# Moving the product of the bias table among the warm-up products of TensorE, its operands first on ScalarE's queue

## The chip, the cores and the metric

The kernel runs on one core of a Trainium2 chip. The time is the device time of one execution in microseconds (us). Three runs of the kernel before took 1035.45, 1034.45 and 1034.37 us; their median is 1034.45 us.

The core has five engines, each of which works through its own list of instructions: TensorE (PE; its weight loads are shown apart as PEld), VectorE (DVE), ScalarE (ACT), GpSimd (POOL) and SyncE (SP, here only issuing DMAs). They wait for each other by semaphores. Sixteen DMA engines carry the transfers, whoever issues them.

## What is computed

One layer of a decoder trunk over 256 positions of width 2048. `h = rmsnorm(x)` is projected to 18512 columns, which three branches share: a causal spatial gating (A), a short gated convolution (B) and a sparse attention (C). Their gated sum goes through one more projection and is added to `x`; a last RMSNorm follows. All inputs and weights are float32. The change touches the bias of branch C:

```python
q, k, v = ...                                   # 8 heads of 128
score = sum_h w[t,h] * relu(iq[t,h] . ik[s])    # 16 index heads of 64
idx = top_k(score, 64)
dist = t - idx
bias = rel_bias[t5_bucket(dist)]                # rel_bias: 32 buckets x 8 heads
logits = q . k_sel * 128 ** -0.5 + bias
```

The bias depends only on the distance between query and key, so a table of 8 heads x 384 distances holds it all. The kernel makes the table as one product: `rel_bias` (32 x 8) against a constant one-hot matrix `buckets` (32 x 384).

## The kernel before

**Products.** Every weight matrix is read in pieces of 256 rows x 512 columns ("subs", 512 KB each) into a ring of four slots (`raw`). For each sub ScalarE rounds the weights to fp32r (`wh`, line 542), VectorE takes the rest (`wl = raw - wh`, line 808), and TensorE adds three products (`hh*wh`, `hh*wl`, `hl*wh`, lines 1263 to 1265) for two tiles of 128 positions and two blocks of 128 rows: 12 matmuls of 512 columns. SP reloads a slot when `wl` of that slot has been made, and ScalarE rounds into a slot when TensorE has used it up (`sub_used`), so the order is set by semaphores that count subs.

**Start.** SP issues the first eight pairs of row blocks (`started`: activations and weights side by side) in eleven transfers, lines 341 and 343, then `w_in`. TensorE meanwhile runs eight products of zeros (`blank`, line 1278, `WARM_UP = 8`), each of which stands in the trace as two matmuls. ScalarE loads its table and takes one square root (line 555), then waits for the first transfer and rounds the first weights (line 566). `early_product` (lines 1288, 1292 and 1296) does the first subs as their operands come.

**Order of the first stages.** After two chunks of `C_Z` (16 subs) come the 16 subs of the index queries, `queries_product(c, g)`, c = 0 and 1, in the first eight of which the index keys are mixed (lines 1329, 1330, 1347, 1348). After sub g = 2 of c = 1 stands `bias_rows()`: the product of the bias table into PSUM bank 5 (line 1317). ScalarE copies the table from PSUM (line 622) in its step c = 3, g = 4. Then follow eight chunks with the index scores (`index_chunk`), and the rest of the projections.

**GpSimd's list** in that time: wait for all of `x`; issue `rel_bias`, `buckets` and three small operands (lines 397 to 401); mask the gating weights (line 403); wait for the index keys; store and reload the index weights (`iw_away`, `head_w`, lines 407 and 409); wait for the table; store it to DRAM (line 412), wait for that, and load it back in four skewed transfers as `bias` (line 415, 256 KB each). The bias is used much later, when the masked bias is made for the attention.

**Memory that is shared.** `onehot`, `rel_b` and `table` lie in `early`, where later chunks write; ScalarE waits for `table_stored` after the first index chunk for that reason. `squared` (the squares of x, line 579) lies in `keep[:, 0, 8 * N:16 * N]`, the place of `bias` as well; `queries` lie in `keep[:, 1]` from `12 * N` on.

Of the kernel before, what the change touches and what calls it, by code (L numbers as in the profile page):

```python
# [22 lines left out]
P = 128  # L23
SEQ = 256
D = 2048
T = SEQ // P
# [3 lines left out]
HEADS = 8  # L30
# [3 lines left out]
BUCKETS = 32  # L34
MAX_DISTANCE = 128
TAPS = 3
TURN = 32
QUARTERS = P // TURN
SKEW = 3 * P
# [4 lines left out]
WARM_UP = 8  # L44
# [3 lines left out]
N = 512  # L48
# [47 lines left out]
def trunk(nc, x, norm_g, w_in, a_ws, a_b, b_conv, p_a, p_b, p_c, w_o, rel_bias, final_g,  # L96
          buckets, started, keys, out):
    table_dram = nc.dram_tensor("bias_table", (HEADS, SKEW), F32).ap()
# [11 lines left out]
    with ExitStack() as ctx:  # L110
# [3 lines left out]
        def sem(name):  # L114
            return ctx.enter_context(nc.semaphore(name))
# [100 lines left out]
        one_root = early[:, 1, 10 * N + 1:10 * N + 2]  # L216
        blank = early[:, 1, 11 * N:11 * N + P]

        onehot = early[0:BUCKETS, 0, 2560:2560 + SKEW]
        rel_b = early[0:BUCKETS, 0, 3072:3072 + HEADS]  # L220
        table = early[0:HEADS, 0, 3584:3584 + SKEW]
        bias = keep[:, 0, 8 * N:12 * N].rearrange("p (h s) -> p h s", h=HEADS)
        bias_m = keep[:, 0, 12 * N:18 * N].rearrange("p (h s) -> p h s", h=HEADS)

# [45 lines left out]

        start_loaded = [sem(f"start_loaded{i}") for i in range(SUB + FINE)]
        xn_loaded = [sem(f"xn_loaded{i}") for i in range(2 * T)]
        ident_ready, small_loaded = sem("ident_ready"), sem("small_loaded")
        raw_loaded = [sem(f"raw_loaded{s}") for s in range(RING)]
        high_split = sem("high_split")
        low_split = sem("low_split")
# [113 lines left out]
        def _(pool):  # L390
# [3 lines left out]
                               pattern=[[-1, P]], channel_multiplier=1).then_inc(ident_ready, 1)  # L394
            for i in range(2 * T):
                pool.wait_ge(xn_loaded[i], 32)
            pool.dma_start(rel_b, rel_bias).then_inc(small_loaded, 16)
            pool.dma_start(onehot, buckets).then_inc(small_loaded, 16)
            pool.dma_start(ab_t[:], a_b).then_inc(small_loaded, 16)
            pool.dma_start(conv_t[:].rearrange("p r k -> p (r k)"), b_conv).then_inc(small_loaded, 16)  # L400
            pool.dma_start(ws_t[:].rearrange("p g t -> p (g t)"), a_ws).then_inc(small_loaded, 16)
            pool.wait_ge(small_loaded, 16 * 5)
            pool.affine_select(out=ws_t[:], in_=ws_t[:], compare_op=ALU.is_ge, fill=0.0, base=0,
                               pattern=[[0, KW], [1, P]], channel_multiplier=-1).then_inc(ws_masked, 1)

            pool.wait_ge(keys_summed, 2)
            pool.dma_start(iw_away, keys_sum[IDX_DIM:]).then_inc(iw_stored, 16)
            pool.wait_ge(iw_stored, 16)
            pool.dma_start(head_w, bass.AP(iw_away.tensor, LATE, [[0, P], [SEQ, IDX_HEADS], [1, IQW]])).then_inc(iw_landed, 16)

            pool.wait_ge(table_ready, 1)
            pool.dma_start(table_dram, table).then_inc(table_stored, 16)
            pool.wait_ge(table_stored, 16)
            for i in range(QUARTERS):
                pool.dma_start(bias[i * TURN:(i + 1) * TURN],
                               bass.AP(table_dram.tensor, P - TURN - i * TURN, [[1, TURN], [SKEW, HEADS], [1, SEQ]])).then_inc(bias_loaded, 16)

            def spill(src, away, spilled):

# [118 lines left out]
        def _(act):  # L538
# [10 lines left out]
            def move(q, dst):  # L549

                act.wait_ge(tile0_done, q + 1)
                act.activation(dst, acc[0], ACT.Copy, scale=inv[:, 0:1]).then_inc(evac[0], 1)

            act.wait_ge(const_ready, 1)
            act.activation(one_root, one, ACT.Sqrt)
            act.wait_ge(start_loaded[0], 16)
# [49 lines left out]
            for c in range(4):  # L606
                for g in range(0 if c else RING, SUB):
                    if (c, g) in ((1, 4), (1, 6), (2, 1), (2, 3)):
                        square(2 * (c - 1) + (g - 1) // 2 - (c == 1))
                    if c == 1 and g == 2:  # L610
                        act.wait_ge(keys_loaded, 16)
                        act.wait_ge(low_split, SUB)
                        act.copy(keys_wh, keys_raw).then_inc(keys_high, 1)
                    if c == 2 and g == 5:
                        act.wait_ge(var_done, 1)
                        act.activation(root, var, ACT.Sqrt).then_inc(root_done, 1)
                    if c == 3 and g == 0:
                        act.wait_ge(keys_done, 1)
                        act.copy(keys_low, bank[5][0:KEYS, SEQ:]).then_inc(keys_copied, 1)
                    if c == 3 and g == 4:  # L620
                        act.wait_ge(table_done, 1)
                        act.copy(table, bank[5][0:HEADS, 0:SKEW]).then_inc(table_ready, 1)
                    if c == 3 and g == 5:
                        high_queries(0)
                    if g == SUB - 1 and c < 2:
                        move_out(c)
                    if g == SUB - 1 and c >= 2:
                        for b in range(IQB):
                            copy_low(c - 2, b)
                    n = SUB * c + g + RING  # L630
                    act.wait_ge(sub_used, n - RING + 1)
                    split(n, n % RING, n // RING)
# [15 lines left out]
                    split_ahead(SUB2, c, SUB, g)  # L648

            index_chunk(0)  # L650
            act.wait_ge(table_stored, 16)
            with act.Fori(1, KW - 1) as c:
                index_chunk(c)
            index_chunk(KW - 1, True)
# [149 lines left out]
        def _(dve):  # L804
# [68 lines left out]

            def sum_queries(c, b):

                dve.wait_ge(iq_copied, IQB * c + b + 1)
                dve.tensor_tensor(reversed_quarters(queries(IQB * c + b)), iq_bank(c, b)[:, 0:IQW].rearrange("p (a b) -> p a b", b=TURN),
                                  low_queries(b).rearrange("p (a b) -> p a b", b=TURN), ALU.add).then_inc(iq_summed, 1)
# [370 lines left out]
        def _(pe):  # L1249
# [25 lines left out]


            for i in range(WARM_UP):
                pe.matmul(bank[4][:, 0:P], blank, blank, start=True, stop=True)
            def early_product(k0, count, slot, wait):

# [29 lines left out]
            for g in range(SUB):  # L1310
                product(SUB + g, g % RING, g, g == SUB - 1, hh, hl, KS * g, CH1 + 1, free=evac)

            def bias_rows():

                pe.wait_ge(small_loaded, 16 * 5)
                pe.wait_ge(keys_summed, 2)
                pe.matmul(bank[5][0:HEADS, 0:SKEW], rel_b, onehot, start=True, stop=True).then_inc(table_done, 1)

            def free_bank(c, b):

                if c and b >= 1:
# [10 lines left out]
            def queries_product(c, g):  # L1332

                n = SUB * (2 + c) + g
                if c == g == 0:
                    pe.wait_ge(keys_split, 1)
                pe.wait_ge(low_split, n + 1)
                w_h, w_l = (w[:, g % RING].rearrange("p (k c) -> p k c", k=KS) for w in (wh, wl))
                for b in range(IQB):
                    if g == 0:  # L1340
                        free_bank(c, b)
                    both = iq_bank(c, b)[:, 0:2 * IQW].rearrange("p (a q) -> p a q", a=2)
                    cols = slice(b * P, (b + 1) * P)
                    for j in range(KS):
                        k = KS * g + j
                        if k < KD - 1:
                            pe.matmul(both, w_h[:, j, cols], hx[:, :, k, LATE:], start=k == 0, stop=False)  # L1347
                            mm = pe.matmul(both[:, 0], w_l[:, j, cols], hh[:, k, LATE:], start=False, stop=False)  # L1348
                            if c == 0 and j == 0:
                                here = KS * g + b // 2  # L1350
                                key = keys_product(here, b % 2 == (here < KD - 1))
                                if g == SUB - 1 and b == IQB - 1:
                                    key.then_inc(keys_done, 1)
                        else:
                            pe.matmul(both[:, 0], w_l[:, j, cols], hh[:, k, LATE:], start=False, stop=False)
                            mm = pe.matmul(both, w_h[:, j, cols], hx[:, :, k, LATE:], start=False, stop=True)
                    if g == SUB - 1 and b < IQB - 1:
                        mm.then_inc(iq_done, 1)
                mm.then_inc(sub_used, 1)

            for c in range(2):
                for g in range(SUB):
                    queries_product(c, g)
                    if c == 1 and g == 2:
                        bias_rows()

            def index(i):

                pe.wait_ge(iq_low, i + 1)
                if first_visit(i) >= 1:  # L1370
                    pe.wait_ge(rel_ready, 2 * i)
                else:
                    pe.wait_ge(ik_ready, 4)
                    pe.wait_ge(table_ready, 1)
                    pe.wait_ge(iq_summed, IQB)
                for t, b in enumerate((3, 5)):
                    here, late = slice(t * P, (t + 1) * P), P if t else LATE
                    into = bank[b][:, 0:2 * (SEQ - late)].rearrange("p (h q) -> p h q", h=2)
                    pe.matmul(into, ik_h[:, here], iq_s[:, :, late:], start=True, stop=False)  # L1379
                    mm = pe.matmul(into, ik_l[:, here], iq_s[:, :, late:], start=False, stop=True)  # L1380
                mm.then_inc(index_done, 1)
# [195 lines left out]
```

## Time and profile before

| | |
|---|---|
| runs (us) | 1035.45, 1034.45, 1034.37 |
| median (us) | 1034.45 |
| profiled execution, its own time (us) | 1035.85 |
| its span, first to last instruction (us) | 1034.1 |
| PE busy | 1024.5 us, 99% |
| PEld busy | 856.2 us, 83% |
| DVE busy | 641.4 us, 62% |
| ACT busy | 486.7 us, 47% |
| POOL busy | 160.8 us, 16% |
| mean granted clock of TensorE | 0.998 |

The page of the profile gives busy times by engine, the chain of work that ended last (followed back from the last instruction, at each step to what released it), and groups of instructions by line. The times in the rows are microseconds from the start of the span, except means and durations that are marked as ns. Matmuls are pipelined: one that lasts 0.39 us can start 0.23 us after the one before. A count such as x4 says that a row holds so many instructions.

### The profile page before, as it was taken

Reading aid. Unit: us, or ns where it says so; the run is one execution under the profiler, and the core shown is the slowest. Engines: PE = TensorE matmul, PEld = TensorE weight load, DVE = VectorE, ACT = ScalarE, POOL = GpSimd, SP = SyncE. Lnnn points to the kernel's source line nnn. Section 1 sums busy time; section 2 is a strip of 40 time slices with the busy share of each in tenths; the row PEclk is TensorE's granted clock in tenths of the full one; section 3 lists DMA queues with packets and bytes.
Section 4 is the critical chain, followed back from the end, with each engine's and each line's share of the span. In section 5 each row is a group of like instructions: output and inputs, shape, how many; then the busy total and the mean of one; then the engine's idle time right before and its main releaser. Section 6 shows DMA issues by size and latency. Waiting matters only on the chain.

```text
span 1034.1 us, 13608 instructions
## 1 busy us (share of the span) xinstructions
PE 1024.5 (99%) x4693; PEld 856.2 (83%) x4693; DVE 641.4 (62%) x819; ACT 486.7 (47%) x572; POOL 160.8 (16%) x232
## 2 busy tenths in 40 slices
PE   9999999999999999999999999999999999999996
PEld 7898888888888888888888888888888888888885
DVE  7556655555676546566666676666666577676555
ACT  7554444444544444444444544444446545544453
POOL 0001000000106000123233231223220010111003
PEclk9999999999999999999999999999999999999999
DMA  8969766666666666877777687888877566788653
GB/s 329 312 204 283 224 184 190 193 185 186 180 203 187 200 188 172 252 223 221 222 219 223 193 258 207 224 241 245 256 227 214 198 201 221 235 270 260 216 189 137
DMA packets 111065, 226.76 MB, mean 219 GB/s; under 512 B 9240, under 2 KB 9552, under 8 KB 110640
## 3 DMA queue, kind: packets, MB, share of 16 engines
q1 hardware_dynamic: 102080, 202.80, 64.4%
q0 software_dynamic: 8800, 23.18, 7.9%
q8 instruction: 22, 0.36, 0.1%
q10 hardware_dynamic: 144, 0.26, 0.1%
q14 instruction: 19, 0.16, 0.0%
HBM read 214.12 MB, written 12.09 MB: 219 GB/s over the span
## 4 chain that ended last, share of the span: by engine, by line
PE 97%; DMA 1%; DVE 1%; ACT 0%; SPq 0%; issue 0%; DVEq 0%; ACTq 0%
PE psum L1263 30%; PE psum L1264 30%; PE psum L1265 30%; PE psum L1347 2%; PE psum L1348 1%; DMA early<-started 1%; PE psum L1292 0%; PE psum L1330 0%; PE psum L1296 0%; PE psum L1430 0%; SPq L341 0%; PE psum L1288 0%; PE psum L1380 0%; PE psum L1379 0%; PE psum L1329 0%; PE psum L1420 0%
## 5 line engine op out<-in xcount | busy, mean ns | idle before, releaser
L808 DVE TENSOR_TENSOR wl<-raw,wh 128x1024 fp32r<-128x1024 f32 x360 | 442.3, 1230 | 358.9 <-ACT wh L542 357.6
L542 ACT CAST wh<-raw 128x1024 fp32r<-128x1024 f32 x360 | 379.1, 1054 | 512.1 <-PE psum L1265 484.3
L1263 PE MATMUL psum<-wh,hx 128*128 128x512 f32 x1180 | 461.2, 391 | 0.0
L1264 PE MATMUL psum<-wl,hx 128*128 128x512 f32 x1180 | 459.3, 389 | 0.0
L1265 PE MATMUL psum<-wh,hx 128*128 128x512 f32 x1180 | 459.3, 389 | 0.0
L1265 PEld LDWEIGHTS psum<-wh,hx 128*128 128x128 f32 x1180 | 221.5, 188 | 46.5
L1263 PEld LDWEIGHTS psum<-wh,hx 128*128 128x128 f32 x1180 | 221.6, 188 | 45.4
L1264 PEld LDWEIGHTS psum<-wl,hx 128*128 128x128 f32 x1180 | 221.6, 188 | 45.2
L1263 PE MATMUL psum<-wh,yh 128*128 128x512 f32 x192 | 74.7, 389 | 0.0
L1264 PE MATMUL psum<-wl,yh 128*128 128x512 f32 x192 | 74.7, 389 | 0.0
L1265 PE MATMUL psum<-wh,yl 128*128 128x512 f32 x192 | 74.7, 389 | 0.0
L1265 PEld LDWEIGHTS psum<-wh,yl 128*128 128x128 f32 x192 | 36.0, 188 | 7.5
L452 POOL TENSOR_SCALAR_AFFINE_SELECT keep<-keep 32x128 f32<-32x128 f32 x16 | 8.1, 507 | 219.5 <-ACT keep L645 170.7
L1264 PEld LDWEIGHTS psum<-wl,yh 128*128 128x128 f32 x192 | 36.0, 188 | 7.5
L1263 PEld LDWEIGHTS psum<-wh,yh 128*128 128x128 f32 x192 | 36.0, 188 | 7.4
L422 POOL DMA_DIRECT2D qk_away<-keep x32 | 20.7, 653 | 110.7 <-DVE keep L1011 105.0
L1347 PE MATMUL psum<-hx,wh 128*128 128x384 f32 x120 | 36.2, 353 | 0.0
L422 POOL DMA_DIRECT2D merged_away<-ws_t x16 | 12.6, 793 | 138.2 <-DVE ws_t L1127 138.2
L422 POOL DMA_DIRECT2D cg_away<-early x32 | 20.7, 654 | 85.7 <-DVE early L1067 85.7
L1348 PE MATMUL psum<-hx,wl 128*128 128x192 f32 x120 | 30.1, 251 | 0.0
L422 POOL DMA_DIRECT2D prob_away<-keep x32 | 19.8, 626 | 60.8 <-DVE keep L1023 60.5
L1348 PEld LDWEIGHTS psum<-hx,wl 128*128 128x128 f32 x120 | 22.8, 190 | 0.7
(190 smaller groups left out, 593.9 us busy)
## 6 DMA issues: line engine op xcount, KB each, us to landing
raw<-w_in SPq DMA_DIRECT2D x280, 512.0 KB, 3.9
raw<-w_o SPq DMA_DIRECT2D x32, 512.0 KB, 3.8
raw<-p_c SPq DMA_DIRECT2D x16, 512.0 KB, 4.2
raw<-p_a SPq DMA_DIRECT2D x16, 512.0 KB, 4.4
raw<-p_b SPq DMA_DIRECT2D x16, 512.0 KB, 4.7
early<-started SPq DMA_DIRECT2D x5, 768.0 KB, 11.0
keep<-x SPq DMA_DIRECT2D x8, 256.0 KB, 4.5
qk_away<-keep POOLq DMA_DIRECT2D x32, 64.0 KB, 3.1
```

The source lines that it names most:

```text
L422: pool.dma_start(bass.AP(away.tensor, i * TURN, [[P, TURN], [TURN * P, count * QUARTERS], [1, TURN]]), src[i * TURN:(i + 1) * TURN].rearra ...
L452: pool.affine_select(out=here, in_=here, compare_op=ALU.is_ge, fill=NEG, base=(i + 1) * TURN - 1, pattern=[[-1, P]], channel_multiplier=-1 ...
L542: act.copy(wh[:, slot, 0:width], raw[:, slot, 0:width]).then_inc(high_split, 1)
L808: dve.tensor_tensor(wl[:, slot, 0:width], raw[:, slot, 0:width], wh[:, slot, 0:width].bitcast(F32), ALU.subtract).then_inc(low_split, 1)
L1263: pe.matmul(into, h, w_h[:, j], start=start, stop=False)
L1264: pe.matmul(into, h, w_l[:, j], start=False, stop=False)
L1265: mm = pe.matmul(into, l, w_h[:, j], start=False, stop=stop)
L1347: pe.matmul(both, w_h[:, j, cols], hx[:, :, k, LATE:], start=k == 0, stop=False)
L1348: mm = pe.matmul(both[:, 0], w_l[:, j, cols], hh[:, k, LATE:], start=False, stop=False)
```

## The change

The product leaves `queries_product` and stands in front of the last of the eight warm-up products, with a wait of its own. Its two operands leave GpSimd's list and are issued first of all on ScalarE's queue, with a semaphore of their own, `buckets_loaded`. Operands and table lie in `keep[:, 1]` from `12 * N` on, where the index queries come later; VectorE therefore waits for `table_stored` before it writes the first of these, and ScalarE's wait after the first index chunk is gone. ScalarE copies the table at its step c = 0, g = 6. TensorE's wait for the copy moves from the first index product to the first query product. On GpSimd's list the store of the table and the four loads of `bias` come in front of the wait for the index keys, with a wait for the squares.

```diff
-        onehot = early[0:BUCKETS, 0, 2560:2560 + SKEW]
-        rel_b = early[0:BUCKETS, 0, 3072:3072 + HEADS]
-        table = early[0:HEADS, 0, 3584:3584 + SKEW]
+        onehot = keep[0:BUCKETS, 1, 12 * N:12 * N + SKEW]
+        rel_b = keep[0:BUCKETS, 1, 13 * N:13 * N + HEADS]
+        table = keep[0:HEADS, 1, 14 * N:14 * N + SKEW]
...
             for i in range(2 * T):
                 pool.wait_ge(xn_loaded[i], 32)
-            pool.dma_start(rel_b, rel_bias).then_inc(small_loaded, 16)
-            pool.dma_start(onehot, buckets).then_inc(small_loaded, 16)
...
-            pool.wait_ge(small_loaded, 16 * 5)
+            pool.wait_ge(small_loaded, 16 * 3)
...
+            pool.wait_ge(table_ready, 1)
+            pool.dma_start(table_dram, table).then_inc(table_stored, 16)
+            pool.wait_ge(table_stored, 16)
+            pool.wait_ge(sq_done, 2 * T)
+            for i in range(QUARTERS):
+                pool.dma_start(bias[i * TURN:(i + 1) * TURN],
...
             pool.wait_ge(keys_summed, 2)
             pool.dma_start(iw_away, keys_sum[IDX_DIM:]).then_inc(iw_stored, 16)
...
-            pool.wait_ge(table_ready, 1)
-            pool.dma_start(table_dram, table).then_inc(table_stored, 16)
-            pool.wait_ge(table_stored, 16)
-            for i in range(QUARTERS):
...
+            act.dma_start(rel_b, rel_bias).then_inc(buckets_loaded, 16)
+            act.dma_start(onehot, buckets).then_inc(buckets_loaded, 16)
             act.wait_ge(const_ready, 1)
             act.activation(one_root, one, ACT.Sqrt)
...
-                    if c == 3 and g == 4:
+                    if c == 0 and g == 6:
                         act.wait_ge(table_done, 1)
                         act.copy(table, bank[5][0:HEADS, 0:SKEW]).then_inc(table_ready, 1)
...
-            act.wait_ge(table_stored, 16)
...
+                if c == b == 0:
+                    dve.wait_ge(table_stored, 16)
                 dve.wait_ge(iq_copied, IQB * c + b + 1)
...
             for i in range(WARM_UP):
+                if i == WARM_UP - 1:
+                    pe.wait_ge(buckets_loaded, 32)
+                    pe.matmul(bank[5][0:HEADS, 0:SKEW], rel_b, onehot, start=True, stop=True).then_inc(table_done, 1)
                 pe.matmul(bank[4][:, 0:P], blank, blank, start=True, stop=True)
...
-            def bias_rows():
-
-                pe.wait_ge(small_loaded, 16 * 5)
-                pe.wait_ge(keys_summed, 2)
-                pe.matmul(bank[5][0:HEADS, 0:SKEW], rel_b, onehot, start=True, stop=True).then_inc(table_done, 1)
...
                 if c == g == 0:
                     pe.wait_ge(keys_split, 1)
+                    pe.wait_ge(table_ready, 1)
...
-                    if c == 1 and g == 2:
-                        bias_rows()
...
-                    pe.wait_ge(table_ready, 1)
                     pe.wait_ge(iq_summed, IQB)
```

## Rows read from the trace of the kernel before

**Rows 1.** The page: shares by engine of the chain that ended last

```profile
PE 97%; DMA 1%; DVE 1%; ACT 0%; SPq 0%; issue 0%; DVEq 0%; ACTq 0%
```

**Rows 2.** Timeline, PE around line 1317: start, length (us), engine, line, out<-in

```profile
79.91 0.81 PE L1317 MATMUL psum<-early 32*8 32x384 f32 x2
80.65 0.44 PE L1347 MATMUL psum<-hx,wh 128*128 128x384 f32 x1
```

**Rows 3.** Timeline, ACT from 77 to 85 us: in brackets the idle time before

```profile
77.75 1.05 ACT L542 CAST wh<-raw 128x1024 fp32r<-128x1024 f32 x1 [1.22 <-PE psum L1348]
80.02 1.05 ACT L542 CAST wh<-raw 128x1024 fp32r<-128x1024 f32 x1 [1.22 <-PE psum L1348]
83.21 1.05 ACT L542 CAST wh<-raw 128x1024 fp32r<-128x1024 f32 x1 [2.14 <-PE psum L1348]
84.16 0.46 ACT L622 COPY early<-psum 8x384 f32<-8x384 f32 x1
```

**Rows 4.** Chain that ended last in order of time, the start: start, length, what

```profile
3.86 8.18 DMA early<-started
...
13.94 1.24 DVE wl L842
15.22 1.20 PE psum L1292 x4
```

**Rows 5.** Timeline, PE from 4.29 to 5.3 us

```profile
4.29 0.63 PE L1278 MATMUL psum<-early 128*128 128x128 f32 x2
4.50 0.42 PE L1278 MATMUL psum<-early 128*128 128x128 f32 x1
5.16 0.73 PE L1288 MATMUL psum<-wh,hx 128*128 128x512 f32 x2 [0.23 <-ACT wh L566]
```

**Rows 6.** Stretches: length, PE busy (matmuls), granted clock, DMA share, GB/s

```profile
1.14:4.93 3.79, 3.78 (x16) 1.00 0.81 250
...
5.16:15.22 10.06, 10.00 (x40) 1.00 1.02 395
15.22:25.49 10.27, 10.27 (x45) 1.00 0.90 335
70.00:100.00 30.00, 30.00 (x189) 1.00 0.85 255
```

**Rows 7.** Timeline, ACT at the start

```profile
0.82 1.28 ACT L555 ACT_TABLE_LOAD   x1 [0.82 <-PEq L1557]
...
4.48 0.62 ACT L566 CAST wh<-keep 128x512 fp32r<-128x512 f32 x1 [2.16 <-DMA keep<-started]
```

**Rows 8.** Lines that issue DMAs: ns min/median/max of one issue, first and last start

```profile
L341 SPq DMA_DIRECT2D keep<-started x2: 398/412/425, 0.8 to 1.3; - x2
L801 ACTq DMA_DIRECT2D out<-keep x1: 994/994/994, 1030.1 to 1030.1; - x1
```

**Rows 9.** DMA issues by line: KB each, median us from issue to landing

```profile
early<-started SPq DMA_DIRECT2D x4, 384.0 KB, 6.3
...
keep<-started SPq DMA_DIRECT2D x1, 392.0 KB, 3.6
...
early<-buckets POOLq DMA_DIRECT2D x1, 48.0 KB, 3.3
```

**Rows 10.** Timelines of ACT, POOL and DVE, 25 to 95 us

```profile
25.53 1.05 ACT L542 CAST wh<-raw 128x1024 fp32r<-128x1024 f32 x1 [1.67 <-PE psum L1296]
60.59 0.18 ACT L579 ACTIVATION_READ_ACCUMULATOR keep<-keep 128x1 f32 x1
55.86 1.09 POOL L403 TENSOR_SCALAR_AFFINE_SELECT ws_t<-ws_t 128x1024 f32<-128x1024 f32 x1 [3.42 <-DMA ws_t<-a_ws]
84.92 0.53 POOL L412 DMA_DIRECT2D bias_table<-early  x1 [1.52 <-ACT early L622]
94.37 2.36 POOL L415 DMA_DIRECT2D keep<-bias_table  x4 [8.93 <-DMA bias_table<-early]
72.50 0.88 DVE L877 TENSOR_TENSOR keep<-psum,keep 128x192 f32<-128x192 f32 x3
```

More of the change, by code:

```diff
@@ L272, in trunk @@
         xn_loaded = [sem(f"xn_loaded{i}") for i in range(2 * T)]
-        ident_ready, small_loaded = sem("ident_ready"), sem("small_loaded")
+        ident_ready, small_loaded, buckets_loaded = sem("ident_ready"), sem("small_loaded"), sem("buckets_loaded")
         raw_loaded = [sem(f"raw_loaded{s}") for s in range(RING)]
@@ L401, in _ @@
             pool.dma_start(ws_t[:].rearrange("p g t -> p (g t)"), a_ws).then_inc(small_loaded, 16)
-            pool.wait_ge(small_loaded, 16 * 5)
+            pool.wait_ge(small_loaded, 16 * 3)
             pool.affine_select(out=ws_t[:], in_=ws_t[:], compare_op=ALU.is_ge, fill=0.0, base=0,
                                pattern=[[0, KW], [1, P]], channel_multiplier=-1).then_inc(ws_masked, 1)
+            pool.wait_ge(table_ready, 1)
[4 more added lines that the diff above has]
+                pool.dma_start(bias[i * TURN:(i + 1) * TURN],
+                               bass.AP(table_dram.tensor, P - TURN - i * TURN, [[1, TURN], [SKEW, HEADS], [1, SEQ]])).then_inc(bias_loaded, 16)
             pool.wait_ge(keys_summed, 2)
@@ L409, in _ @@
             pool.dma_start(head_w, bass.AP(iw_away.tensor, LATE, [[0, P], [SEQ, IDX_HEADS], [1, IQW]])).then_inc(iw_landed, 16)
-            pool.wait_ge(table_ready, 1)
-            pool.dma_start(table_dram, table).then_inc(table_stored, 16)
-            pool.wait_ge(table_stored, 16)
-            for i in range(QUARTERS):
-                pool.dma_start(bias[i * TURN:(i + 1) * TURN],
-                               bass.AP(table_dram.tensor, P - TURN - i * TURN, [[1, TURN], [SKEW, HEADS], [1, SEQ]])).then_inc(bias_loaded, 16)
             def spill(src, away, spilled):
```

## The prediction

> **What bounds the kernel now.** I read the chain that ended last first: 97% of it is TensorE [rows 1]. So an instruction taken from TensorE's list shortens the time by what it holds up, unless TensorE then waits for something else. Next, the chain in order of time, to see where TensorE is not yet the bound: up to 15.22 us it runs through the start transfers, which occupy 8.18 us of it, and through ScalarE's and VectorE's rounding; from the matmul at 15.22 us on it is TensorE [rows 4]. The stretches say the same: 40 matmuls in the 10.06 us before that point, 45 in the 10.27 us after it, and 30.00 of 30.00 us busy from 70 to 100 us, where the bias product stands [rows 6]. So there are two questions: what the product costs at 80 us, where nothing hides it, and what it costs in front of 5.16 us, where the start transfers may.
>
> **What is removed.** The two matmuls of the bias product begin at 79.91 us, and the next query product at 80.65 us [rows 2]; around them stand small gaps. The whole cost is read best from the beat of that stage. ScalarE's roundings, released by TensorE's use of a sub, start at 77.75, 80.02 and 83.21 us: 2.27 us apart without the bias product and 3.19 us with it [rows 3]. The difference, 0.92 us, is the gain if TensorE is the bound before and after; the bound on the other side is the 0.74 us between the two starts. I take 0.92.
>
> **What is added at the start, on TensorE.** The warm-up is 16 matmuls between 1.14 and 4.93 us [rows 6], and the first weight product starts at 5.16 us, 0.23 us after the engine fell idle [rows 5]. Seven of eight products are over when the fifteenth matmul would start, at 4.29 us. From there on the list is: wait for the operands, two bias matmuls, the last warm-up product, the first weight product.
>
> How long the bias product takes here is not how long it takes at 80 us. There two of 384 columns last 0.81 us [rows 2], one of them some 0.48, so one follows the other by 0.33 us: 0.86 ns a column. The warm-up's matmuls of 128 columns, float32 as well, follow each other by 4.50 - 4.29 = 0.21 us [rows 5]: 1.64 ns a column, about twice as much. The profile gives the granted clock as 1.00 in both stretches [rows 6], so by that row alone it would be one level, 2.4 GHz; by the spacing the warm-up runs at the lower one, 1.2 GHz. The nearest row is the warm-up, since the product stands in it, so I price it by 1.64 ns: 384 x 1.64 = 0.63 us for one, 1.26 us for two, and 0.42 us for the last warm-up product. By the other level they would be 0.66 and some 0.21 us.
>
> The Trainium skill bears on this: TensorE: Matmul & The Clock Gate, Part 1, says that the lower level is the state of an idle array and that activity lifts it. By that rule the price at the start is the dearer one, as the spacing says and the clock row does not; by the clock row the first weight product would start at 4.70 + 0.66 + 0.21 = 5.57 us, within the spare time worked out below, and the sum would be -0.92 + 0.2 = -0.72 us instead of -0.63.
>
> **When the operands are there.** ScalarE issues two transfers from 0.82 us on. One issue takes 0.41 us on SP at the same time, but 0.99 us in the only row that ScalarE's queue has, where SP issues beside it [rows 8]. So the second begins between 1.23 and 1.81 us. The same 48 KB took 3.3 us from issue to landing on GpSimd's queue; the first start transfer, 392 KB, takes 3.6 us; later ones, with others in front of them, 6.3 us [rows 9]. That gives landings from 4.5 us (1.23 + 3.3) to 8.1 us (1.81 + 6.3). I take 4.7 us: the same transfer, and an issue near SP's. A landing before 4.29 us would leave the start of the product where TensorE's list puts it.
>
> So: 4.70 + 1.26 + 0.42 = 6.38 us for the first weight product, 1.22 us later than now. Does that reach the end? Between 5.16 and 15.22 us TensorE has 40 matmuls; at the rate after that, 10.27 / 45 = 0.228 us, they need 9.12 us, so 0.94 us of these 10.06 are waits for operands that a later start uses up. What is over is 1.22 - 0.94 = 0.28, say 0.29 us with rounding. Thus 4.41 us is the landing up to which the start costs nothing on TensorE, and beyond it a us costs a us.
>
> **What is added at the start, elsewhere.** The two transfers are 49 KB, in a stretch in which the DMA engines carry 395 GB/s at a share of 1.02 [rows 6]: 0.12 us for the bytes, and an estimate of 0.2 us with 32 short rows of `rel_bias`; 0 if they fall where the engines are not full (a share of 0.81 from 1.14 to 4.93 us). This moves the operand at 15.22 us, not TensorE's list, so it stands beside the 0.29 and the larger one counts: 0.29 us. On ScalarE the issues push the table load back; 0.8 to 2.0 us of issue stand against 2.16 us in which it waits for the first transfer anyway [rows 7]. Cost nothing, but with two issues of 0.99 us only 0.2 us of that cover is left; without it the first rounding and all behind it would start later, one us for one.
>
> **What moves later.** ScalarE's copy of the table (0.46 us [rows 3]) now stands before the rounding at 25.53 us, in front of which the engine idles 1.67 us [rows 10]; hidden. TensorE's wait for the copy at the first query product, near 50 us, is long met, and the wait in front of the first index product goes without effect. GpSimd issues the store of the table after its masking, at about 57 us instead of 84.92, and the four loads of `bias` after the squares, from about 61 us instead of 94.37 [rows 10]. VectorE's new wait stands at 72.50 us, in front of the query sums and, behind them, the roundings of all later subs; the store has then had some 15 us, against 9.4 us in the busiest stretch (84.92 to 94.37). Cost nothing. The loads, 1 MB, run beside the weights 33 us earlier; TensorE was busy throughout from 70 to 100 us [rows 6], into which the loads of now fall, so I count nothing at the new place and nothing gained at the old one; a wait there would cost its length. Two fewer issues in front of GpSimd's small operands change nothing that is waited for.
>
> **Sum.** -0.92 + 0.29 = -0.63 us: the profiled execution of span 1034.1 and own time 1035.85 us would have 1033.5 and 1035.2. That execution is 1.4 us above the median of the runs, which all the rest refers to: 1034.45 - 0.63 = 1033.8 us. Its own range, from the free start (-0.92, 1033.5) to a landing at 5.1 us (-0.92 + 0.69 = -0.23, 1034.2).
>
> **Rivals.**
> - *The operands land late (slower).* The first eleven transfers keep the DMA engines at a share of 1.02 [rows 6], and the small ones must get between them. What speaks for it: start transfers issued from 1.7 us on take 6.3 us [rows 9]. Against: the transfer on another queue took 3.3 us beside the weights. TensorE stands still at the wait with all weight products behind it. From a landing at 5.3 us on the change loses (4.41 + 0.92); at 8.1 us it costs 8.1 - 4.41 = 3.7 us, so +2.8 us, 1037.2 us. Chance 0.11. The Trainium skill (DMA: Bandwidth & Descriptors, Issuing engines are not separate DMA queues) says that transfers of all issuers run on the same 16 engines and interleave: by it another queue buys no lane of its own, but no place at the end either, which is what 3.3 us shows.
> - *The gain isn't there.* The 0.92 us at 80 us are partly a wait for rounded weights that falls elsewhere once the product is gone. Against it: ScalarE, which rounds first, idles 1.22 us per sub there [rows 3], so the rounded weights come ahead of TensorE. Then the sum is 0 to +0.3: 1034.6 us. Chance 0.06.
> - *The pause cools the array.* If the wait for the operands leaves the array at the level of the warm-up for the first weight products, these take twice 0.228 us. For all 40 that is +9.1 - 0.94 - 0.92 = +7.3 us, 1041.7 us; for the first ten it disappears in the spare time. For it: the warm-up is cut at 4.29 us. Against: it is a pause of half a us behind three us of products. Chance 0.03.
>
> **How the numbers follow.** The forecast has 0.80. The range from 1033.0 to 1035.4 us takes it in with the scatter of single runs (1 us between the three), the second rival, and the first up to a landing at 6.3 us. A measurement here tells from no change only what exceeds 0.2%, 2.07 us. No case gains that; I leave 0.03 for what I did not see. Slower by that much is a landing after 7.4 us, half of the first rival, and most of the third: 0.09. The rest, 0.88, is within it.
>
> **What would show it.** In the changed kernel: the beat of the roundings near 80 us is 2.27 us throughout; the bias matmuls stand between 4.3 and 6 us, 0.6 us apart rather than 0.33; the first weight product starts near 6.4 us; the matmul after VectorE's line 842, now at 15.22 us, at about 15.5; ScalarE still idles before its first rounding; no matmul waits between 60 and 100 us. A first weight product after 7.3 us, or idle time of TensorE behind 16 us, would prove me wrong.

## The result, and the profile after

Over 22 runs each the changed kernel has a median of 1037.53 us (1034.29 to 1038.88), the kernel before 1035.45 us (1034.37 to 1037.51): ratio 1.0016, 95% interval 1.001 to 1.0022. By the ratio the change made the kernel slower by about 1.7 us (1.0 to 2.3), by the medians by 2.1 us, where 0.63 us less was forecast; the measured time lies above the range of 1033.0 to 1035.4 us. Some of that distance is the starting point: the three runs that the forecast was taken from have a median of 1034.45 us, 1.0 us below that of the 22. Three of the 22 runs, at 1034.29, 1034.62 and 1034.62 us, lie 0.8 to 1.2 us below the kernel before, which is the forecast or better; the next stands at 1036.29 us.

The first trace of the changed kernel has a span of 1035.6 us and an own time of 1037.29 us. Its chain is TensorE's almost from the start (the page, shares by engine; compare [rows 1]):

```profile
PE 98%; DVE 1%; DMA 0%; ACT 0%; issue 0%; ACTq 0%; DVEq 0%
```

TensorE at the start, which answers to [rows 5] (start, length, line, out<-in, count, idle before):

```profile
1.14 3.36 PE L1284 MATMUL psum<-early 128*128 128x128 f32 x14 [1.14 <-DVE early L822]
5.01 1.44 PE L1283 MATMUL psum<-keep 32*8 32x384 f32 x2 [0.52 <-DMA keep<-buckets]
6.39 0.80 PE L1284 MATMUL psum<-early 128*128 128x128 f32 x2
6.84 1.20 PE L1294 MATMUL psum<-wh,hx 128*128 128x512 f32 x2
7.84 1.05 PE L1298 MATMUL psum<-wl,hx 128*128 128x512 f32 x2
8.69 1.05 PE L1302 MATMUL psum<-wh,hx 128*128 128x512 f32 x2
9.54 0.85 PE L1294 MATMUL psum<-wh,hx 128*128 128x512 f32 x2
10.23 0.62 PE L1298 MATMUL psum<-wl,hx 128*128 128x512 f32 x2
```

The distance from one start to the next isn't printed and has to be worked out: from one pair of weight matmuls to the next it is 0.85 us at 7.84 and 8.69 us, and 0.46 us from 10.23 us on. So the array runs at the lower level, 1.2 GHz, until about 9.9 us, although the granted clock of every stretch reads 1.00. One matmul of 512 columns lasts 0.63 us at the lower level and 0.39 us at the higher, which is how the rise from the lower to the higher level is read below.

ScalarE, answering to [rows 7], and then to [rows 10] and [rows 3]:

```profile
0.83 0.42 ACTq L554 DMA_DIRECT2D keep<-rel_bias  x1
1.28 0.44 ACTq L555 DMA_DIRECT2D keep<-buckets  x1
...
4.36 0.62 ACT L568 CAST wh<-keep 128x512 fp32r<-128x512 f32 x1 [1.11 <-DMA keep<-started]
...
27.68 1.05 ACT L542 CAST wh<-raw 128x1024 fp32r<-128x1024 f32 x1 [1.30 <-PE psum L1302]
...
77.63 1.05 ACT L542 CAST wh<-raw 128x1024 fp32r<-128x1024 f32 x1 [0.72 <-PE psum L1349]
79.90 1.05 ACT L542 CAST wh<-raw 128x1024 fp32r<-128x1024 f32 x1 [1.22 <-PE psum L1349]
82.18 1.05 ACT L542 CAST wh<-raw 128x1024 fp32r<-128x1024 f32 x1 [1.22 <-PE psum L1349]
```

The rounding that started at 25.53 us before starts at 27.68: 2.15 us lost in the start. The beat near 80 us is 2.27 and 2.28 us, with no 3.19: 0.92 us gained there. The last rounding of a weight, in the kernel before and in the changed one:

```profile
1014.80 1.06 ACT L542 CAST wh<-raw 128x1024 fp32r<-128x1024 f32 x1 [1.67 <-PE psum L1265]
```

```profile
1016.08 1.06 ACT L542 CAST wh<-raw 128x1024 fp32r<-128x1024 f32 x1 [1.67 <-PE psum L1268]
```

So 1.28 us of loss are left there, and the tail behind it adds 0.2. GpSimd's moved transfers hold nothing up:

```profile
59.14 0.52 POOL L406 DMA_DIRECT2D bias_table<-keep  x1
63.55 2.36 POOL L410 DMA_DIRECT2D keep<-bias_table  x4 [3.89 <-ACT keep L581]
```

### The profile page after: what moved, and what is told of

Same layout as the page of the kernel before. It is cut to its first block, busy times and chain, and to the rows that moved or that the text cites. A ratio compares the mean times of both kernels' runs of the same rounds, so it can differ in the third digit from the quotient of the medians.

```text
span 1035.6 us, 13608 instructions
## 1 busy us (share of the span) xinstructions
PE 1025.6 (99%) x4693; PEld 857.5 (83%) x4693; DVE 641.3 (62%) x819; ACT 486.9 (47%) x572; POOL 159.4 (15%) x230
## 4 chain that ended last, share of the span: by engine, by line
PE 98%; DVE 1%; DMA 0%; ACT 0%; issue 0%; ACTq 0%; DVEq 0%
PE psum L1267 30%; PE psum L1266 30%; PE psum L1268 30%; PE psum L1348 2%; PE psum L1349 1%; PE psum L1294 1%; PE psum L1298 1%; PE psum L1302 1%; PE psum L1330 0%; DMA keep<-buckets 0%; PE psum L1428 0%; PE psum L1378 0%; PE psum L1377 0%; PE psum L1329 0%; PE psum L1418 0%
```

## Experiments

Times are medians; ratios are to the kernel before, run on the same chip in between. The kernels are named by their edit.

**Four kernels that move pause and product apart** (11 or 12 runs each; the kernel before 1035.47 us, 35 runs).

*Zeros, no wait:*

```diff
-                    pe.wait_ge(buckets_loaded, 32)
-                    pe.matmul(bank[5][0:HEADS, 0:SKEW], rel_b, onehot, ...)
+                    pe.wait_ge(blank_ready, 2)
+                    pe.matmul(bank[5][0:HEADS, 0:SKEW], blank[0:BUCKETS, 0:HEADS], zeros, ...)
```

> The bias product stands in front of the last warm-up product as in the changed kernel, but multiplies zeros that VectorE has set, and waits for no transfer (the bias is left out of the result). Theory 1 (the pause of TensorE while it waits for the operands keeps the array at its lower clock until about 9.7 us): no pause here, the first weight product starts near 6.0 us and follows at 0.23 us per matmul of 512 columns; 0.9 us below the kernel before. Theory 2 (the 32 x 8 product itself, 1.4 us with little of the array in use, does it): the first weight products are 0.43 us apart until some 9 us, as in the changed kernel; 0.3 to 1.0 us above the kernel before. Theory 3 (where the clock rises is chance from run to run and not due to the change): neither the product nor the pause matters, about 0.9 us below.

Measured: 1036.21 us (1034.06 to 1038.41), ratio 1.0006 (0.9998 to 1.0015). In its first trace the clock rose at 5 us, while the product ran; by itself that favours theory 1 or 3, but the runs lie up to 4.35 us apart and their median isn't below the kernel before.

*The wait alone in the warm-up, the product behind the first pair of weight matmuls:*

```diff
                 if i == WARM_UP - 1:
                     pe.wait_ge(buckets_loaded, 32)
-                    pe.matmul(bank[5][0:HEADS, 0:SKEW], rel_b, onehot, ...)
...
+                if k0 == 0:
+                    pe.wait_ge(buckets_loaded, 32)
+                    pe.matmul(bank[5][0:HEADS, 0:SKEW], rel_b, onehot, ...)
                 pe.wait_ge(*low)
```

> Only the wait for the operands stands in front of the last warm-up product; the bias product itself comes behind the first pair of weight matmuls. Theory 1: TensorE pauses about 0.5 us, the first weight product starts near 5.5 us and the first weight matmuls are 0.43 us apart until some 9 us; 1 to 2 us above the kernel before. Theory 2: no slow weight matmuls; 0.6 to 0.9 us below the kernel before. Theory 3: 0.6 to 0.9 us below.

Measured: 1036.64 us, ratio 1.0015 (1.0002 to 1.0027), in two groups: seven runs from 1034.42 to 1036.69 us and five from 1038.84 to 1040.43. Its trace is of the first group (1035.19 us). The warm-up matmul before the pause is at the lower level (0.42 us), the one behind it at the higher, as is the bias product (0.48 us per matmul), so here the clock rose although TensorE paused:

```profile
4.07 0.42 PE L1283 MATMUL psum<-early 128*128 128x128 f32 x1
5.07 0.38 PE L1283 MATMUL psum<-early 128*128 128x128 f32 x1 [0.58 <-DMA keep<-buckets]
```

*The product behind the first pair, no wait in the warm-up* (the second part of the edit above alone):

> The warm-up is as in the kernel before, without wait or product; the bias product with its wait comes behind the first pair of weight matmuls, where the spare 0.94 us in front of 15.22 us covers it. Theories 1 and 2: the clock rises near 5 us as before, the product takes some 0.7 us there, and the time is 0.7 to 0.9 us below the kernel before. Theory 3: the same on the average, with as wide a spread as the changed kernel has.

Measured: 1036.14 us (1034.76 to 1037.03), ratio 1.0002 (0.9993 to 1.001). A miss for theories 1 and 2: not faster than before, though in its trace the last rounding of a weight starts at 1013.79 us, 1.0 us earlier than in the kernel before.

*Ten warm-up products:*

```diff
-WARM_UP = 8
+WARM_UP = 10
```

> The changed kernel with ten warm-up products instead of eight: nine of them last until about 5.0 us, when the operands are there, so that there is no pause; the real bias product then stands in front of the tenth. Theory 1: the clock rises near 5 us, the first weight product starts near 6.2 us; 0.6 to 0.9 us below the kernel before. Theory 2: the product, 1.3 us at the lower clock, comes in the way of the rise as in the changed kernel; the first weight matmuls are 0.43 us apart, 1 to 1.7 us above the kernel before. Theory 3: 0.6 us below.

Measured: 1035.34 us, ratio 0.9998 (0.9989 to 1.0006); nine runs up to 1035.92 us, two at 1037.5. The trace is one of these two: no pause before the product, and yet slow weight matmuls until 10.2 us.

```profile
5.28 1.44 PE L1283 MATMUL psum<-keep 32*8 32x384 f32 x2
...
9.81 0.85 PE L1294 MATMUL psum<-wh,hx 128*128 128x512 f32 x2
10.50 0.40 PE L1298 MATMUL psum<-wl,hx 128*128 128x512 f32 x1
```

So a pause is not needed for a late rise. No theory fitted all four kernels: executions of one kernel lay 2.3 to 6 us apart.

**Second and third traces of unchanged kernels**, to see how the rise of the clock differs from execution to execution.

> The kernel before, unchanged, for a second trace of its start. Theory A (the point at which the clock rises differs from execution to execution; the spare time in front of 15.22 us hides that in the kernel before, and a kernel that has spent this time on the bias product pays for it): the 0.43 us spacing of the first weight matmuls may last to some point between 5 and 8 us, and yet the matmul behind VectorE's first long rounding (now 15.22 us) starts less than 0.5 us later. Theory B (the clock rises near 5 us in every execution of this kernel, and the missing gain of the kernel with the product behind the first pair is lost later): it rises near 5 us again.

> The kernel before, for a third trace of its start. Theory A (the rise of the clock differs from execution to execution, and the spare time hides it): a rise between 5 and 8 us, the start of the stage behind 15 us less than 0.5 us later whatever it is. Theory B (always near 5 us): near 5 us.

Measured: 1035.87 and 1035.6 us. The clock rises between 6.6 and 7.0 us in one and near 7.1 us in the other, not near 5 us as in the first trace. TensorE of these two, single matmuls, and the first rounding behind the start:

```profile
6.14 0.63 PE L1292 MATMUL psum<-wl,hx 128*128 128x512 f32 x1
6.97 0.40 PE L1296 MATMUL psum<-wh,hx 128*128 128x512 f32 x1
...
25.32 1.05 ACT L542 CAST wh<-raw 128x1024 fp32r<-128x1024 f32 x1 [1.66 <-PE psum L1296]
```

```profile
5.77 0.63 PE L1292 MATMUL psum<-wl,hx 128*128 128x512 f32 x1
7.05 0.47 PE L1296 MATMUL psum<-wh,hx 128*128 128x512 f32 x1
...
25.36 1.05 ACT L542 CAST wh<-raw 128x1024 fp32r<-128x1024 f32 x1 [1.66 <-PE psum L1296]
```

The rounding at 25.53 us in the first trace starts at 25.32 and 25.36 us in these. So in the kernel before the spare time swallows a rise that is 2 us later. Theory A holds for this kernel, theory B doesn't.

> The changed kernel, unchanged, for a second trace. If product and pause keep the clock low in most executions: slow weight matmuls until 8 to 11 us again, and about 1037.5 us. If the first trace was an unlucky draw: rise near 5 us and about 1034.5 us.

> The changed kernel, for a third trace: slow weight matmuls until 8 to 11 us and about 1037.5 us if product and pause hold the clock back; near 5 us and 1034.5 us otherwise.

Measured: 1037.13 us with a rise near 9.9 us again, and 1035.05 us with an early rise. The second of these, where the last warm-up matmul before the pause lasts 0.27 us instead of 0.42 and the bias matmuls 0.48 us each instead of 0.80:

```profile
4.02 0.27 PE L1284 MATMUL psum<-early 128*128 128x128 f32 x1
5.06 0.48 PE L1283 MATMUL psum<-keep 32*8 32x384 f32 x1 [0.76 <-DMA keep<-buckets]
...
6.82 0.39 PE L1298 MATMUL psum<-wl,hx 128*128 128x512 f32 x1
```

Its pause is the longest of the three, 0.76 us against 0.52 and 0.3, and it is the execution that gained: its last rounding starts at 1013.81 us, 0.99 us before that of the kernel before (1014.80). But its clock had risen at 4.0 us, before the pause began, so it doesn't tell what a pause does to a clock that hasn't risen.

> The kernel with the product behind the first pair of weight matmuls, unchanged, for a second trace. Theory A: the rise lies anywhere from 5 to 8 us; each slow matmul in front of it delays the first sub behind the start by 0.2 us, and the span is longer by as much. Theory B: rise near 5 us, first stage as in its first trace, and where the time is above 1035.1 us the difference stands behind 100 us.

> The kernel with the product behind the first pair of weight matmuls, for a third trace. Theory A: rise between 5 and 8 us, and a later rise shifts all behind by 0.2 us per slow matmul. Theory B: rise near 5 us.

Measured: 1035.88 and 1035.34 us; rise by 5.1 and near 6 us, the rounding behind the start at 25.38 and 25.70 us.

> The kernel with the product of zeros and no wait, unchanged, for a second trace. If the 32 x 8 product alone can hold the rise back: slow weight matmuls until 8 us or more in some executions, this one perhaps. If only the pause can: rise before 8 us.

> The kernel with ten warm-up products, for a second trace. No pause stands in it, so if only the pause holds the clock back, the rise lies before 8 us this time; if the product alone can, a rise at 8 us or later may come again.

Measured: 1037.01 and 1037.34 us, both with a late rise and no pause. The kernel with zeros (the second bias matmul, then weight matmuls):

```profile
5.02 0.84 PE L1286 MATMUL psum<-early 32*8 32x384 f32 x1
...
9.80 0.58 PE L1301 MATMUL psum<-wl,hx 128*128 128x512 f32 x1
10.45 0.39 PE L1305 MATMUL psum<-wh,hx 128*128 128x512 f32 x1
```

**Size of the product, the gain alone, and two other places** (11 runs each; the kernel before 1035.31 us, 33 runs).

*Zeros of full width* (edit to the kernel with zeros):

```diff
-                    pe.matmul(bank[5][0:HEADS, 0:SKEW], blank[0:BUCKETS, 0:HEADS], zeros, ...)
+                    pe.matmul(bank[5][:, 0:SKEW], blank, zeros, ...)
```

> As the kernel with the product of zeros and no wait, but the product in the warm-up has 128 rows and 128 columns of weights instead of 32 and 8, over the same 384 columns (the bias is left out of the result). Theory A1 (a narrow product of 1.3 us holds the clock's rise back): here the rise comes by 8 us in all or nearly all executions, and the median is 0.3 to 0.9 us below that of the kernel with the narrow product, at 1035.4 us or less. Rival (any foreign product, or the later start of the weight products, does it): as with the narrow product, about 1036.2 us and a rise near 10 us in most.

Measured: 1035.34 us (1034.21 to 1036.37), ratio 0.9997 (0.9988 to 1.0006): 0.03 us above its kernel before, where the narrow product stood 0.74 above, and no run above 1036.4. The product runs at the lower level here too, for about as long as the narrow one (1.28 us against 1.38 from its first matmul to the next instruction's), and the clock rises near 7.1 us:

```profile
4.92 0.85 PE L1286 MATMUL psum<-early 128*128 128x384 f32 x1
...
6.85 0.53 PE L1301 MATMUL psum<-wl,hx 128*128 128x512 f32 x1
7.46 0.39 PE L1305 MATMUL psum<-wh,hx 128*128 128x512 f32 x1
```

*No product* (the product and its wait taken out; ScalarE copies `zeros` instead of bank 5):

> The changed kernel without any bias product and without a wait of TensorE for its operands; ScalarE copies zeros into the table (the bias is left out of the result). This measures the term of the prediction for the place at 80 us alone: 0.92 us below the kernel before on both theories. If it is not below, something else in the change (transfers on ScalarE's queue, GpSimd's new order) costs about as much.

Measured: 1034.45 us, 0.86 below the kernel before; ratio 0.9993 (0.9984 to 1.0002), as expected, with an interval that just takes in 1. So the transfers on ScalarE's queue and GpSimd's new order cost nothing that shows.

*The product in front of the fourth sub:*

```diff
             for g in range(FINE, SUB):
+                if g == FINE:
+                    pe.wait_ge(buckets_loaded, 32)
+                    pe.matmul(bank[5][0:HEADS, 0:SKEW], rel_b, onehot, ...)
```

> The bias product stands in front of the fourth sub of the start, near 13.4 us, where the clock has risen by all traces so far and TensorE still waits twice for operands (0.1 and 0.35 us in the first trace of the kernel before). Theory A: product 0.66 us at the higher clock plus gaps, 0.45 us of it in those waits where the clock rose early and none where it rose late; 0.1 to 0.5 us below the kernel before and a spread no wider than that of the kernel before. Theory B (later stalls eat the gain): no better than the kernel before.

Measured: 1035.52 us (1034.44 to 1036.81), ratio 1.0 (0.9991 to 1.0009). No gain can be told. In its trace the clock rose near 7 us, and the product pushes the rounding behind the start to 26.35 us, 0.82 later than in the first trace of the kernel before and 1.0 later than in the two with a rise near 7 us: with such a rise nothing is spare.

```profile
14.40 0.81 PE L1310 MATMUL psum<-keep 32*8 32x384 f32 x2
...
26.35 1.06 ACT L542 CAST wh<-raw 128x1024 fp32r<-128x1024 f32 x1 [1.30 <-PE psum L1299]
```

*The product behind the first pair once more:*

> The kernel with the product behind the first pair of weight matmuls once more, on the same chip as the kernel without product. Theory A: it stands between the kernel before and the kernel without product, 0.3 to 0.8 us above the latter, since late rises are paid in full. Theory B: its distance to the kernel without product is nil and both are no faster than before.

Measured: 1035.38 us (1034.33 to 1038.93), ratio 1.0006 (0.9997 to 1.0015), 0.93 above the kernel without product. Its trace (1038.14 us) shows this kernel with the product at the lower level, and what that does to the rise:

```profile
6.79 0.84 PE L1294 MATMUL psum<-keep 32*8 32x384 f32 x1
...
9.87 0.63 PE L1291 MATMUL psum<-wh,hx 128*128 128x512 f32 x1
10.29 0.58 PE L1298 MATMUL psum<-wl,hx 128*128 128x512 f32 x1
```

**The pause alone, and a table without TensorE** (11 runs each; the kernel before 1035.61 us, 21 runs).

*Wait, no product* (the kernel without product, with this):

```diff
             for i in range(WARM_UP):
+                if i == WARM_UP - 1:
+                    pe.wait_ge(buckets_loaded, 32)
```

> The kernel without any bias product, with TensorE's wait for the operands in front of the last warm-up product (the bias is left out of the result): the pause alone, about 0.5 us. If the pause holds the clock's rise back as the narrow product does: slow weight matmuls until 9 us or later in a good part of the executions, and a median of 1035.5 us or more with a wide spread. If only the narrow product does: the rise comes by 8 us, and the time is at most 0.3 us above that of the kernel without product and wait, some 0.6 to 0.9 us below the kernel before.

Measured: 1035.23 us (1033.87 to 1036.41), ratio 0.9995 (0.9986 to 1.0004). The median lies between what was expected of the two answers, 0.38 us below its kernel before, so some cost of the pause is not excluded. The runs don't decide it either: no run reached 1037 us, but in this kernel a late rise needn't. In its trace the first weight product starts at 5.53 us. A rise near 10 us would mean ten slow matmuls at 0.2 us more each, with 0.4 us of later start and less the 0.94 us of spare time, 1.5 us on top of the 1034.45 us without product: by this estimate 1036 us, where three of its eleven runs lie (1036.06, 1036.08 and 1036.41 us). And in that trace the clock had risen before the pause:

```profile
4.04 0.27 PE L1286 MATMUL psum<-early 128*128 128x128 f32 x1
5.29 0.38 PE L1286 MATMUL psum<-early 128*128 128x128 f32 x1 [0.97 <-DMA keep<-buckets]
```

*The table on GpSimd* (the kernel before, without `buckets`, `bias_rows()` and ScalarE's copy):

```diff
+            runs = bucket_runs()
+            for k, first, last in runs:
+                pool.tensor_copy(table[:, first:last], rel_t[:, k:k + 1].to_broadcast([HEADS, last - first])).then_inc(table_ready, 1)
...
-                    if c == 1 and g == 2:
-                        bias_rows()
```

> The kernel before with the bias table made by GpSimd, which copies each head's 32 bucket values across the runs of distances that share a bucket (32 small copies between 57 and 78 us, where GpSimd idles); TensorE has no bias product and ScalarE no copy of it, and start and warm-up are those of the kernel before. The full result is computed. Both theories of the start: 0.92 us below the kernel before (0.6 to 1.2), since nothing in the start is touched. If it is not below, the 0.92 us are not gained at 80 us either.

Measured: 1034.55 us (1034.16 to 1035.45), 1.06 us below the kernel before; ratio 0.9991 (0.9982 to 1.0). It has the lowest median beside its own kernel before and a narrow spread. Its 32 copies take 7.2 us where GpSimd idles, and the beat near 80 us is even:

```profile
56.34 7.23 POOL L405 COPY early<-early 8x143 f32<-8x143 f32 x32
```

```profile
77.29 1.05 ACT L543 CAST wh<-raw 128x1024 fp32r<-128x1024 f32 x1 [1.22 <-PE psum L1340]
79.56 1.06 ACT L543 CAST wh<-raw 128x1024 fp32r<-128x1024 f32 x1 [1.23 <-PE psum L1340]
```

## Why the prediction was wrong

**What held.** The 0.92 us at 80 us are gained: the beat shows it in every trace of the changed kernel, and from the rounding behind the start to the last one its three traces take 988.4 us, those of the kernel before 989.3. The two kernels with neither product nor pause on TensorE are 0.86 and 1.06 us faster, by intervals that reach 1. The operands landed at 4.97 us (issue at 1.28, 3.7 us) instead of 4.7. The two bias matmuls took 5.01 to 6.39 us, 1.38 instead of 1.26, by the lower level as priced; the last warm-up product 0.45. ScalarE's cover held: 0.42 and 0.44 us per issue, not 0.99, and 1.11 us of idle time left. Nothing waited on the moved transfers.

**What failed** is the step "at the rate after that, 0.228 us, they need 9.12 us". The product was priced by its own length, and the 40 weight matmuls behind it at the higher level. Where the clock rises late they are not at it. In the first trace of the changed kernel eight matmuls take 3.39 us from 6.84 to 10.23 us instead of 8 x 0.228 = 1.82: 1.57 us. The first of them is 1.68 us late (6.84 - 5.16, 1.22 forecast). Together 3.25 us, of which 2.15 reach the rounding behind the start, so some 1.1 us were swallowed (0.94 forecast): 2.15 - 0.92 = 1.23 us, close to the 1.28 at the last rounding.

The third rival had the consequence, at a chance of 0.03, and priced it wrongly. Of the first ten it says that the extra time "disappears in the spare time". But ten cost 10 x 0.228 = 2.28 us, and the 0.94 us of spare time were used up by the later start already. With the rest of the sum that is -0.92 + 0.29 + 2.28 = +1.65 us, close to the 1.7 us measured; the case was at hand and its cost was put at nothing. Its sum for all 40 leaves out the 1.22 us of later start as well.

**Why the clock rises late.** That rival laid it on the pause. The runs show that the product is enough, without a pause. In all six traces in which the 32 x 8 product ran wholly at the lower level (0.80 us and more per matmul: twice in the changed kernel, once with zeros, twice with ten warm-up products, once behind the first pair), the clock rose between 9.8 and 10.7 us; four of these have no pause for operands in front of it. In the seven in which it had risen while the product ran or sooner, no weight matmul behind the product was slow. Nor were merely the late draws picked out: in five other traces the clock was still low at 6.2 us too, two of the kernel before and those of the kernels without product, with the product in front of the fourth sub and with the full product, and there it rose between 6.6 and 7.3 us. With a full 128 x 128 product of about the same length no run lay above 1036.37 us; that only the width matters rests on this one trace and these eleven runs.

What the pause adds stays open. With pause and product 14 of the 22 runs of the changed kernel lie above 1037 us; with the product in the same place and no pause it is 4 of 23 (two of 12 with zeros, two of 11 with ten warm-up products). These kernels weren't run side by side, but the difference is large: the pause may well make the late rise more frequent. No trace shows it delaying a rise by itself; the one trace with a pause while the clock was still low and no product right behind it, the kernel with the wait alone in the warm-up, has the rise in that pause.

**Why it does not lose every time.** In the seven traces without a bias product in front of it the rise was seen between 4 and 7.3 us (three of the kernel before, and those of the kernels without product, with the wait alone, with the table on GpSimd, and with the product in front of the fourth sub). If it comes before the product, the change gains as forecast (1035.05 us with its trace; the three runs near 1034.5 us fit this, but were not traced). If not, it loses. And the spare 0.94 us is not free in every execution: read from one trace with an early rise, it is what hides a later rise in the others, as the second and third traces of the kernel before show. In the one trace with the product in front of the fourth sub this accounts for the missing gain. For the product behind the first pair it does so in part only: in three of its four traces the product was hidden, and the last rounding came 0.5 to 1.1 us earlier than in the kernel before; the fourth had a late rise, and what its other runs lost isn't shown. The five runs above 1038 us of the kernel with the wait and the late product were not traced either; four of them lie above 1039 us, while the one traced late rise behind the first pair took 1038.14 us, so that they are late rises is a guess.

The Trainium skill's rule that I had weighed (TensorE: Matmul & The Clock Gate, Part 1: the idle array is at the lower level and activity lifts it) agrees with the traces so far as they show the warm-up at 1.64 ns a column and the weight matmuls behind it 0.43 us apart at first and 0.23 us apart later. What I did not ask is what a small product in the warm-up does to the rise.

## What to carry to other kernels

Before work is put into a warm-up, ask what it does to the clock of everything behind it, and not only how long it lasts; here a product with 32 x 8 weights between warm-up products of 128 x 128 was the wrong thing to put there. Price a rival to the end: slow matmuls cost their extra time unless spare time is left that nothing else has used. Spare time in front of the first bound stage is to be read from several executions: here one trace showed 0.94 us of it, two others needed it. A small table need not come from the bound engine: 32 copies on an idle one made it at no cost that shows.

## What was not expected of the hardware

The granted clock read 1.00 in every stretch of every start, while the same matmul of 512 columns lasted 0.63 us in one and 0.39 us in another; the level has to be read from durations. Some executions also lose up to a us near 786 us, where TensorE waits for ScalarE, which waits for a transfer (`ya_away`): the kernel with zeros in its first trace, ScalarE's wait being 2.5 us against 1.0 in the first trace of the kernel before.

```profile
PE psum L1269 <- ACT keep L553: 0.9, 1, 0.9
```

Two more traces have that wait of TensorE (0.4 us with the product in front of the fourth sub, 0.2 us in the last trace of the product behind the first pair), those of the kernel before have not. Two others lose 0.9 us behind the last matmul, where VectorE and ScalarE wait for GpSimd: the kernel without product (1036.35 us in its trace) and the second trace of the product behind the first pair.

```profile
1025.27 0.49 DVE L1216 TENSOR_SCALAR keep<-keep,stats 128x512 f32<-128x512 f32 x1 [1.34 <-POOL keep L536]
```

Both add to the scatter, and what sets them off stays open.
